# D times x in the SSM preparation: one GpSimd product per tile in place of sixteen ScalarE activations

### What does this kernel compute?

```python
c_x = c_x.reshape(b, t, SSM_HEADS, SSM_HEAD_DIM)
...
y_f, ss_f = ssd_scan(c_x * dt[:, :, 0, :, None], da[:, :, 0], c_b, c_c, s_ssm0[:, 0])
y_b, ss_b = ssd_scan(rev(c_x * dt[:, :, 1, :, None]), rev(da[:, :, 1]), rev(c_b), rev(c_c), s_ssm0[:, 1])
y = y_f + rev(y_b) + lp['ssm_d'][:, None] * c_x
```

### Which lines change?

The sixteen activations of a tile, their drain and their waits are taken out of ScalarE's stream. GpSimd makes the whole of `d_x` of a tile in one product of 128x1024 elements, right behind `x_rest` and ahead of the loads of the next decay rows. The factor is the row of D, each value read for 64 columns (`over` repeats an operand along a new last axis). From the third tile on the product waits until the sums that read the same buffer are done.

```diff
--- before.py
+++ after.py
@@ -2065,17 +2065,6 @@
                             hs = slice(8 * half, 8 * half + 8)
                             src = PSUM[:, 1536 + 1024 * half:2560 + 1024 * half].rearrange("p (h l) -> p h l", l=P)
                             act.activation(e_ssm[d][:, hs], src, ACT.Exp).then_inc(sp_e, 1)
-                        if d == 0:
-                            act.drain()
-                            if t == 0:
-                                act.wait_ge(u_done, l * 4 + 4)
-                            if t == 1:
-                                act.wait_ge(xy_stored, l * 160 + 160)
-                            if t >= 2:
-                                act.wait_ge(sp_yd, (n - 1) * 2)
-                        for h in ((0, 1, 2, 3, 4, 5), range(6, SH))[d]:
-                            last = act.activation(d_x[p][:, h], xt[p][:, h * SP_:(h + 1) * SP_], ACT.Copy, scale=rows[:, 80 + h:81 + h])
-                    last.then_inc(sp_dx, 1)
                     if l < NEXT and t:
                         act.wait_ge(mod_used, next_done(l, t - 1))
                         act.activation(next_rows[t % 2][:], bank(7, GW, GW), ACT.Copy).then_inc(mod_row, 1)
@@ -2402,6 +2391,10 @@
                         pool.wait_ge(xy_stored, l * 160 + 160)
                         pool.sem_inc(waits_held, 1)
                     pool.tensor_tensor(x_rest[p][1][:], xt[p][:, 0:D_MODEL].rearrange("p (h q) -> p h q", q=SP_), over(dt_rest[:, 1, t], SP_), ALU.mult).then_inc(pool_made, 1)
+                    if t >= 2:
+                        pool.wait_ge(sp_yd, (l * NT + t - 1) * 2)
+                        pool.sem_inc(waits_held, 1)
+                    pool.tensor_tensor(d_x[p][:], xt[p][:, 0:D_MODEL].rearrange("p (h q) -> p h q", q=SP_), over(rows[:, 80:96], SP_), ALU.mult).then_inc(sp_dx, 1)
                     if 1 <= t < NS:
                         next_decays(t + 1)
```

### What did one profiled run look like?

The page is one execution under the profiler, slowest core; times in us unless marked ns, Lnnn a source line. Parts: engine busy times, 40 slices in busy tenths (PEclk is TensorE's granted clock), DMA queues, the critical chain, the costliest instruction groups (busy, mean ns, idle before and its releaser), DMA issues.

```text
span 3883.9 us, 68807 instructions
## 1 busy us (share of the span) xinstructions
PE 3684.4 (95%) x29219; PEld 3474.7 (89%) x29219; DVE 2042.8 (53%) x2522; ACT 1089.9 (28%) x1952; POOL 640.1 (16%) x698
## 2 busy tenths in 40 slices
PE   7999999999899898899999999999998998889998
PEld 5999999999888776899989999999998786588998
DVE  5531454233478786585375215523325887856743
ACT  4111121122344562331122111112224446332311
POOL 1110111122400233100011101112233003510000
PEclk8999999999899999999999999999998999999999
DMA  6332223333621387752333322332336114776422
GB/s 240 109 105 91 76 86 94 92 124 108 250 60 39 129 285 239 244 168 77 103 119 105 98 78 86 92 91 91 121 119 224 53 37 166 259 244 191 139 87 96
DMA packets 361202, 506.52 MB, mean 130 GB/s; under 512 B 82528, under 2 KB 284872, under 8 KB 357968
## 3 DMA queue, kind: packets, MB, share of 16 engines
q1 hardware_dynamic: 309880, 375.22, 29.6%
q0 software_dynamic: 35040, 103.09, 8.8%
q10 hardware_dynamic: 16000, 24.12, 1.9%
HBM read 330.62 MB, written 171.73 MB: 129 GB/s over the span
## 4 chain that ended last, share of the span: by engine, by line
PE 70%; issue 9%; DVE 9%; DMA 3%; SPq 3%; DVEq 2%; ACT 2%; POOL 1%; ACTq 0%; POOLq 0%
PE PSUM L828 10%; PE PSUM L830 10%; PE PSUM L829 10%; PE PSUM L1338 4%; PE PSUM L1340 4%; PE PSUM L1339 4%; PE PSUM L1617 3%; PE PSUM L1452 3%; PE PSUM L1439 2%; PE PSUM L1749 2%; PE PSUM L1750 2%; PE PSUM L1751 2%; PE PSUM L1418 1%; PE PSUM L1419 1%; SPq L690 1%
## 5 line engine op out<-in xcount | busy, mean ns | idle before, releaser
L828 PE MATMUL PSUM<-h_hi,w_hi 128*128 128x384 f32 x2400 | 804.8, 335 | 3.5 <-ACT conv_in L1923 1.8
L829 PE MATMUL PSUM<-h_lo,w_hi 128*128 128x384 f32 x2400 | 803.0, 335 | 0.0
L830 PE MATMUL PSUM<-h_hi,w_lo 128*128 128x384 f32 x2400 | 802.9, 335 | 0.0
L828 PEld LDWEIGHTS PSUM<-h_hi,w_hi 128*128 128x128 f32 x2400 | 451.4, 188 | 8.3 <-issue 8.2
L829 PEld LDWEIGHTS PSUM<-h_lo,w_hi 128*128 128x128 f32 x2400 | 451.3, 188 | 0.0
L830 PEld LDWEIGHTS PSUM<-h_hi,w_lo 128*128 128x128 f32 x2400 | 451.3, 188 | 0.0
L2302 POOL DMA_DIRECT2D proj_d<-leave x140 | 131.8, 942 | 1405.5 <-DVE leave L2633 542.5
L1338 PE MATMUL PSUM<-h_hi,w_hi 128*128 128x384 f32 x960 | 325.1, 339 | 0.0
L1339 PE MATMUL PSUM<-h_lo,w_hi 128*128 128x384 f32 x960 | 321.2, 335 | 0.0
L1340 PE MATMUL PSUM<-h_hi,w_lo 128*128 128x384 f32 x960 | 321.2, 335 | 0.0
L2739 DVE TENSOR_REDUCE row_max<-PSUM 128x1 f32<-128x1152 f32 x128 | 173.5, 1355 | 95.2 <-PE PSUM L1419 95.0
(11 more groups left out here) (399 smaller groups left out, 7272.0 us busy)
## 6 DMA issues: line engine op xcount, KB each, us to landing
proj_d<-leave POOLq DMA_DIRECT2D x140, 512.0 KB, 3.9
w_raw<-in_w_in SPq DMA_DIRECT2D x54, 1024.0 KB, 5.4
gdn_tile_d<-g_out SPq DMA_DIRECT2D x18, 1536.0 KB, 7.2
wide_br<-proj_d SPq DMA_DIRECT2D x48, 576.0 KB, 4.4
xs<-ssm_tok_d SPq DMA_DIRECT2D x32, 640.0 KB, 6.1
ssm_tok_d<-x_rest SPq DMA_DIRECT2D x36, 512.0 KB, 3.5
w_in<-in_w_in SPq DMA_DIRECT2D x16, 1024.0 KB, 6.2
av_t<-gdn_tile_d SPq DMA_DIRECT2D x28, 512.0 KB, 5.7
```

The source lines that it names most:

```text
L828: pe.matmul(dst, wh, x_hi[:, k, lo:hi], start=(k == 0), stop=False)
L829: pe.matmul(dst, wh, x_lo[:, k, lo:hi], start=False, stop=False)
L830: last = pe.matmul(dst, wl, x_hi[:, k, lo:hi], start=False, stop=(k == kt - 1))
```

### How long did it take before?

| | |
|---|---|
| median of 3 runs | 3888.42 us (3886.09 to 3894.1) |
| profiled execution, its own time | 3885.57 us |
| its span | 3883.9 us, 68807 instructions |
| TensorE (PE) matmul busy | 3684.4 us, 95% |
| VectorE (DVE) busy | 2042.8 us, 53% |
| ScalarE (ACT) busy | 1089.9 us, 28% |
| GpSimd (POOL) busy | 640.1 us, 16% |
| `d_x`, L2077 on ACT | 288 activations, median 338 ns |
| `x_rest`, L2404 on POOL | 18 products, 1896 to 2904 ns, median 1897 ns |
| `x_rest`, L2886 on DVE | 18 products, 1217 to 1224 ns |

### Faster or slower?

About level: a run takes 0.4% more time than it did.

The kernel after the change takes 3902.35 us (median of 5 runs, 3898.91 to 3906.18), against 3886.35 us for the kernel before (5 runs, 3881.43 to 3894.1). The ratio is 1.004, with a 95% interval from 1.0027 to 1.0053. So it is slower, by some 10 to 21 us. The profiled execution has a span of 3900.7 us.

A forecast was written before the change was run, and what follows sets the result against it. The prediction took the chain of waits through VectorE to bound the middle of the preparation. Ten times 0.89 is 8.9 us, plus about 1 us where the second layer starts; 3888.4 + 9 gave 3897 us, range 3888 to 3904.

The forecast's parts named there:

- ScalarE's part is worth at most 0.33 us per tile: Mid-preparation tiles: removing ScalarE's activations saves at most the 0.33 us the second w_ssm waits for its exponential.
- w_ssm is held by the GpSimd product: First w_ssm on VectorE: the added GpSimd product shuts it out for 1.22 us; rival, not held: 3885 to 3888 us.
- 0.89 us more per tile: VectorE's w_ssm in each tile: held 1.22 us, 0.33 us falls into the existing wait, leaving 0.89 us more.
- Ten tiles carry it, four and six: VectorE carries the chain of waits in some four first-layer and six second-layer tiles: ten times 0.89 is 8.9 us.
- About 1 us at the start of the second layer: Second layer's second tile: GpSimd's x_rest queues behind d_x, which may add about 1 us.
- Nothing at the start of the first layer: First tiles of the first layer: they wait for DMA, so no added time was counted there.
- its last step: The forecast's closing sum for the whole kernel: 3888.4 + 9 is 3897 us.

### Why was the prediction right on the direction and off on its sizes?

The main cause of the slowdown: GpSimd's new product and VectorE's product of the exponentials (w_ssm) shut each other out. Both operands of each lie in SBUF. GpSimd is in first, w_ssm lasts 2.27 us where it lasted 1.22 us, and the chain of waits runs through this held w_ssm in every tile in the middle of the stage, so that the tile period grows from 11.46 to 12.10 us. With the same GpSimd product moved beside VectorE work whose large operand lies in PSUM (x_dt), the period was 11.41 to 11.43 us in the middle of the second layer and the time 3886.73 us, against 3885.56 us for the kernel before (ratio 1.0, interval 0.9989 to 1.0011). With GpSimd's loads of the next decay rows put ahead of the product, it hit VectorE's x_rest instead, which also reads two SBUF operands (3.29 us in place of 1.22), and the time was 3914.74 us. These two kernels do the work of the changed one; only the order of GpSimd's jobs differs. The other way round shows at the start of the second layer, in the kernel before as after: GpSimd's x_rest begins 0.08 us behind VectorE's x_rest there and lasts 2.9 us in place of 1.90.

The page "SBUF — State Buffer" of the Trainium skill, section "Who interferes with whom", states that a VectorE instruction with two SBUF inputs contends with a GpSimd instruction that reads SBUF, and that the later one blocks. The trace agrees: 2.27 us against 1.22 us, with w_ssm starting 0.71 us behind the product. Which one is the later can't be taken from the records everywhere: the x_rest that was held for 2.07 us starts 0.29 us ahead of the product by its record. The same section of the Trainium skill states that a VectorE instruction with at most one SBUF input, outside the two-port modes, does not contend. The run with the moved product agrees: two x_dt side by side with it took 1.28 us together, as they did before.

Point by point:

- *ScalarE's part is worth at most 0.33 us per tile.* Right as a bound. With the activations gone and no product in the later tiles the period was 11.42 us, so it was worth 0.04 us. The second w_ssm still waits 0.28 us for its exponential in the run with the moved product: that exponential then waits for TensorE's exponents, which come almost as late as the activations did (in the run with the loads ahead of the product the exponents end at 1392.30 us and the exponential starts at 1392.32 us).
- *w_ssm is held by the GpSimd product.* Right, at the place named. It was forecast from a VectorE sum in the scan that took 2.92 us beside a GpSimd product and 1.23 us without one; that 1.23 us sum was not alone, but ran beside GpSimd's fills (MEMSET, 1458.94 to 1460.39 us in the kernel before), which read no operand.
- *0.89 us more per tile (1.22 us held, less the 0.33 us wait).* Too much: it is 0.64 us. The forecast let the first w_ssm start anew after the product, 1.22 us late. It lasts 1.05 us longer (2.27 less 1.22), and the second one starts 0.08 us before the record of the first ends (it starts 2.19 us after it). Those 0.17 and 0.08 us are the difference.
- *Ten tiles carry it, four and six.* Eleven do: the starts of VectorE's x_rest from the fourth to the ninth tile of the first layer, and from the third to the ninth of the second, are the measure. That is 11 times 0.64, some 7.0 us, where the forecast had 8.9.
- *About 1 us at the start of the second layer, as GpSimd's x_rest of the second tile queues behind the first product.* The queue is there, the size was too small. From the first to the third x_rest on VectorE in that layer it was 20.54 us and is now 22.67 us, so 2.1 us more. In the second tile w_ssm starts at 3262.20 us, while GpSimd's late x_rest still runs (3260.81 to 3262.71 us), and the product behind it (from 3262.67 us) lasts 2.88 us. The pair of w_ssm takes 4.44 us, where it took 2.73 us before:

```profile
3262.20 4.44 DVE L2872 TENSOR_TENSOR w_ssm<-e_ssm,cb 128x1024 f32<-128x1024 f32 x2
```

In the kernel before:

```profile
3256.08 1.22 DVE L2879 TENSOR_TENSOR w_ssm<-e_ssm,cb 128x1024 f32<-128x1024 f32 x1
3257.58 1.23 DVE L2879 TENSOR_TENSOR w_ssm<-e_ssm,cb 128x1024 f32<-128x1024 f32 x1 [0.28 <-ACT e_ssm L2067]
```

- *Nothing at the start of the first layer, as its first tiles wait for DMA.* It has 1.1 us (35.40 to 36.46 us for the first three steps), though these steps range from 35.40 to 38.82 us over the profiles of the five kernels, so that how much the change makes there is open.
- *Not foreseen:* two tiles of the second layer were longer still, at a lower granted clock, 1.2 us together (below).

From the first to the last x_rest of the two layers this adds up to 4.24 and 7.17 us, 11.4 us in all, where the terms of the forecast add up to 9.9; its last step added 9. The spans of the two profiled executions differ by 16.8 us. The other 5.4 us are 4.7 ahead of the first x_rest (4.0 of them ahead of the first preparation, where the change touches nothing), 2.8 won back between the two preparations and 3.6 behind the second; the kernel before itself ranged over 20 us in 23 runs. Whether a part of these 5.4 us belongs to the change stays open.

The forecast of 3897 us was 5 us short. It added 9 us, where the medians differ by 16.0 us, and it started from 3888.4 us, some 3 us above the median of the 23 runs. Too much per tile made up in part for too little at the starts. So the direction and the place were foreseen, but that 3902.35 us lies within 3888 to 3904 us is in part luck.

### What carries over to other kernels?

Before work goes to GpSimd because it is idle, look at what VectorE does in the very microseconds in which the new instruction will run: beside a VectorE product of two SBUF operands one of the two engines waited here, beside one whose large operand lies in PSUM neither did. The same 1.90 us product cost nothing, 0.64 us or 2.07 us per tile, by its place in GpSimd's stream alone. And an engine's busy time didn't tell what could be gained by freeing it: ScalarE lost 67 us of work here and the time that came back was 0.04 us per tile.

### What did the runs show that was not expected?

In the second layer after the change, the tile whose x_rest starts at 3290.75 us is followed by one in which TensorE's matmuls take 0.63 us where the same ones take 0.39 us later:

```profile
3292.71 1.28 PE L1543 MATMUL PSUM<-cst,xin 128*128 128x128 f32 x10 [1.95 <-DVE y_acc L2846]
...
3295.06 0.63 PE L1533 MATMUL PSUM<-s_row,s_col 128*128 128x512 f32 x1
...
3300.17 0.39 PE L1533 MATMUL PSUM<-s_row,s_col 128*128 128x512 f32 x1
...
3300.62 1.30 DVE L2872 TENSOR_TENSOR w_ssm<-e_ssm,cb 128x1024 f32<-128x1024 f32 x1
```

Busy time by stretch of the same run (window, us, busy us and instructions of PE, PEld, DVE, ACT, POOL, then the granted clock as a share of full speed, DMA share, GB/s) shows the clock:

```profile
3280.00:3290.00 10.00, 8.96 (x138) 7.61 (x140) 8.64 (x11) 5.19 (x6) 5.15 (x5) 1.00 0.60 213
3290.00:3300.00 10.00, 8.05 (x114) 6.92 (x110) 7.65 (x10) 3.35 (x4) 3.58 (x4) 0.83 0.63 216
3300.00:3310.00 10.00, 8.30 (x120) 6.88 (x122) 9.78 (x12) 4.17 (x6) 3.42 (x6) 1.00 0.49 162
```

The granted clock falls to 0.83 as the mean of that stretch; between 3295 and 3297 us it is 0.50, which is 1.2 GHz in place of 2.4. TensorE had sat idle for 1.95 us before. In the kernel before the clock is 1.00 throughout this part of the stage, with a wait of 1.31 us at the same place. The idle time alone doesn't explain it: two tiles and one tile earlier in the changed kernel TensorE sat idle for 2.99 and 1.95 us at this place (up to 3268.52 and 3280.62 us), and the clock stayed at 1.00. In the slow tile TensorE is late, so w_ssm comes when the GpSimd product is nearly over and lasts only 1.30 us; the tile is longer all the same, 12.5 us from x_rest to x_rest (3290.75 to 3303.27). What makes the clock fall there and not elsewhere was not tried.

In the run with the loads put ahead of the product, the held x_rest of VectorE starts, by its record, 0.29 us ahead of the GpSimd product that holds it (1394.52 and 1394.81 us). So the order of two starts in the records doesn't tell which engine is held when they lie that close; the duration does.
